# DeltaNet convolution: taps read from the projection's PSUM bank, history columns added apart, PSUM banks split 3 and 5

**Trace summary.** The page is one execution under the profiler, slowest core; times in us unless marked ns, Lnnn a source line. Parts: engine busy times, 40 slices in busy tenths (PEclk is TensorE's granted clock), DMA queues, the critical chain, the costliest instruction groups (busy, mean ns, idle before and its releaser), DMA issues.

```text
span 2151.8 us, 41416 instructions; the slowest of 8 cores (2136.2 to 2151.8 us)
## 1 busy us (share of the span) xinstructions
PE 1784.2 (83%) x10611; PEld 987.9 (46%) x10611; DVE 1567.2 (73%) x2843; ACT 1450.7 (67%) x2521; POOL 331.6 (15%) x484
## 2 busy tenths in 40 slices
PE   3788778888888887667688989898966899999998
PEld 2556657465656566223232222222222455555554
DVE  3788887969696776465677877888834767878766
ACT  4877778777878685456569999999923534444444
POOL 3431231324232342000002000000020100010000
PEclk9788998999999898788889999999988899999999
DMA  8501011010100022211107000000089822142131
GB/s 180 88 12 60 21 41 50 11 51 10 41 11 2 21 43 38 59 49 35 35 3 127 1 1 1 1 1 1 1 181 266 164 90 88 60 112 81 69 99 60
DMA packets 60323, 121.87 MB, mean 57 GB/s; under 512 B 22850, under 2 KB 32066, under 8 KB 58052
## 3 DMA queue, kind: packets, MB, share of 16 engines
q1 hardware_dynamic: 39652, 92.46, 14.0%
q0 software_dynamic: 20448, 26.76, 8.4%
HBM read 108.21 MB, written 33.55 MB: 66 GB/s over the span
## 4 chain that ended last, share of the span: by engine, by line
PE 53%; DVE 14%; ACT 13%; issue 12%; DMA 4%; POOL 1%; SPq 1%; DVEq 1%; ACTq 0%; POOLq 0%
PE upps L1087 12%; PE downps L1099 7%; PE pO L1033 7%; PE slot L1012 5%; ACT PT L1368 4%; PE projps L769 4%; DVE acc L1491 3%; PE coreps L874 3%; PE coreps L868 3%; PE dfps L971 3%; DMA xr<-xl 3%; PE dfv L986 2%; DVE PaP L1673 2%; PE coreps L871 2%; DVE raw L1685 1%
## 5 line engine op out<-in xcount | busy, mean ns | idle before, releaser
L1368 ACT ACTIVATE PT<-slot 128x1024 bf16<-128x1024 f32 x368 | 343.5, 1047 | 7.3 <-PE slot L1012 6.7
L1417 ACT ACTIVATE uacc<-upps,pp_s 128x384 f32<-128x384 f32 (+1 forms) x264 | 165.4, 635 | 251.6 <-PE upps L1087 242.7
L1733 DVE SCALAR_TENSOR_TENSOR uacc<-upps,pp_s,uacc 128x384 f32<-128x384 f32 (+1 forms) x528 | 270.7, 568 | 32.0 <-ACT uacc L1417 31.6
L1033 PE MATMUL pO<-PT,Vd 128*128 128x512 bf16 (+3 forms) x832 | 243.2, 374 | 20.1 <-DVE raw L1685 17.7
L1491 DVE SCALAR_TENSOR_TENSOR acc<-stg,pp_s,acc 128x512 f32<-128x512 f32 (+1 forms) x252 | 220.7, 884 | 8.6
L769 PE MATMUL projps<-xnT,wbuf 128*128 128x512 bf16 (+2 forms) x832 | 211.2, 403 | 8.2 <-ACT rsb L1205 3.8
L1673 DVE TENSOR_TENSOR PaP<-PaP,PT 128x1024 bf16<-128x1024 bf16 x240 | 175.5, 731 | 22.0 <-ACT PT L1368 2.4
L1012 PE MATMUL slot<-qTd,kTd 64*128 64x512 bf16 (+3 forms) x832 | 159.0, 374 | 26.7 <-ACT PT L1368 24.5
L1099 PE MATMUL downps<-Wd,act 128*128 128x512 bf16 x704 | 155.4, 382 | 3.4 <-DVE act L1743 3.4
L1087 PE MATMUL upps<-hnT,wup 128*128 128x386 bf16 (+1 forms) x1056 | 155.7, 309 | 2.0 <-DVE uacc L1733 2.0
L1087 PE MATMUL upps<-hnT,wbuf 128*128 128x386 bf16 (+1 forms) x864 | 130.9, 313 | 21.2 <-SPq L721 19.7
(11 more groups left out here) (228 smaller groups left out, 3480.6 us busy)
## 6 DMA issues: line engine op xcount, KB each, us to landing
out<-ht SPq DMA_DIRECT2D x48, 512.0 KB, 4.4
ht<-out SPq DMA_DIRECT2D x32, 512.0 KB, 4.0
xt<-xl SPq DMA_DIRECT2D x22, 512.0 KB, 4.0
xs<-xnT SPq DMA_DIRECT2D x8, 1024.0 KB, 4.0
xr<-xl SPq DMA_DIRECT2D x16, 512.0 KB, 6.0
wbuf<-w_in POOLq DMA_DIRECT2D x56, 128.0 KB, 3.9
Wd<-w_down POOLq DMA_DIRECT2D x22, 256.0 KB, 14.7
wup<-w_up POOLq DMA_DIRECT2D x16, 352.0 KB, 22.7
```

What stands on the lines that cost most here:

```text
L1033: ins = P.matmul(pO[:, m * 512 + off:(m + 1) * 512], lhsT=Vd[:, kb * 512 + hp * 128:kb * 512 + (hp + 1) * 128], rhs=PT[p % NPT][:, m * 512 ...
L1368: A.activation(out=PT[p % NPT][:], in_=slot(("S", p))[:], func=AF.Exp, scale=0.125).then_inc(at_act.sem, 1)
L1417: A.activation(out=uacc[n % 3][w][:, 0:N], in_=up_ps[(2 * n + w) % 6][:, 2:N + 2], func=AF.Identity, scale=pp[:, wc + 2:wc + 3], bias=pp[: ...
L1733: V.scalar_tensor_tensor(out=uacc[n % 3][w][:, 0:N], in0=up_ps[(2 * n + w) % 6][:, j:j + N], scalar=pp[:, wc + j:wc + j + 1], in1=uacc[n % ...
```

**Timings so far.**

| | before |
|---|---|
| median of 3 runs | 2166.68 us (2165.48 to 2242.93) |
| the profiled execution | 2154.57 us, its slowest core's span 2151.8 us |
| spans of the 8 cores | 2136.2 to 2151.8 us |
| granted TensorE clock, mean of the span | 0.925 to 0.931 of full speed |
| TensorE (matmul) busy | 1784.2 us, 83% of the span |
| VectorE busy | 1567.2 us, 73% |
| ScalarE busy | 1450.7 us, 67% |
| GpSimd busy | 331.6 us, 15% |

**Task.**

```python
def causal_dwconv(x, w, b=None):
    K, C = w.shape
    y = lax.conv_general_dilated(
        x, w[:, None, :].astype(x.dtype), window_strides=(1,), padding=[(K - 1, 0)],
        dimension_numbers=('NWC', 'WIO', 'NWC'), feature_group_count=C)
    return y if b is None else y + b.astype(x.dtype)
...
        proj = rms_norm(h, norm1_w[l]) @ w_in[l]
        dq, dk, dv, dz, da, db, fq, fk, fv = jnp.split(proj, IN_SPLITS, axis=-1)
        qkv = jax.nn.silu(causal_dwconv(jnp.concatenate([dq, dk, dv], axis=-1), dn_conv_w[l]))
        cq, ck, cv = jnp.split(qkv, (DN_QK, 2 * DN_QK), axis=-1)
        q_a = l2_norm(cq.reshape(B_, S_, DN_HEADS, DN_HEAD_K))
        k_a = l2_norm(ck.reshape(B_, S_, DN_HEADS, DN_HEAD_K))
        v_a = cv.reshape(B_, S_, DN_HEADS, DN_HEAD_V)
        ...
        o_a = gated_delta_rule(q_a, k_a, v_a, g_a, beta_a).astype(h.dtype)
```

**Modification.** The copy to SBUF is gone, and so is the buffer `stg`. ScalarE's instruction on the projection now multiplies by the last tap's weight and writes the accumulator; VectorE adds the other three taps and reads the projection's PSUM bank for each, shifted by one, two and three columns. A projection's bank is thus held until `t3` and not until `st`. The history's share in a tile's first three columns is worked out apart: ScalarE saves the last three columns of each projection (`ho`), GpSimd makes of them one sum for four channel groups in five small instructions (`c0` to `c4`), and VectorE adds it to three columns (`t4`). The eight PSUM banks of the stage are split 3 for projections and 5 for chunks in place of 2 and 6, and the list scheduler is given the new steps and estimates, so that it may give another order.

```diff
-    halo = sb(ph, "halo", [128, 12 * 3], F32)
-    stg = bufs(ph, "stg", 3, [128, 515], F32)
-    acc = bufs(ph, "acc", 6, [128, 512], F32)
+    halo = bufs(ph, "halo", 2, [128, 12 * 3], F32)
+    front = bufs(ph, "front", 2, [128, 12 * 3], F32)
+    part = sb(ph, "part", [128, 12 * 2], F32)
+    NACC = 6
+    acc = bufs(ph, "acc", NACC, [128, 512], F32)
...
-    proj_ps = banks(ph, "projps", 2)
-    core_ps = banks(ph, "coreps", 6)
+    proj_ps = banks(ph, "projps", 3)
+    core_ps = banks(ph, "coreps", 5)
...
+    def has_front(tt, cc):
+        return tt > 0 and cc in tile_chains(tt - 1) and not first_col(tt, cc)
+    def last_tap(tt, cc):
+        return ("t4" if has_front(tt, cc) else "t3", tt, cc)
...
-    plan = Plan({"proj": 2, "core": 6})
+    plan = Plan({"proj": 3, "core": 5})
...
-            stg_free = [("t3",) + old3, ("ho",) + old3] if old3 else []
-            acc_free = [(("si",) if old6[1] in VC else ("mu",)) + old6] if old6 else []
-            step(("pj", tt, cc), "pe", 2100 * f, at, [("xnT", 4 * tt + 3)] + ahead + stg_free, banks=[("proj", [("st", tt, cc)])])
-            if N == 512:
-                step(("hi", tt, cc), "pool", 350, at, [("ho", tt - 1, cc)] + stg_free)
-            step(("st", tt, cc), "act", 600 * f, at, [("pj", tt, cc)] + stg_free)
-            step(("ho", tt, cc), "pool", 250, at, [("st", tt, cc), ("hi", tt, cc)])
-            step(("t0", tt, cc), "dve", 490 * f, at + 0.1, [("st", tt, cc), ("hi", tt, cc)] + acc_free)
+            acc_free = [(("si",) if old[1] in VC else ("mu",)) + old] if old else []
+            keep = [("ho", tt, cc)] if tt < 7 else []
+            step(("pj", tt, cc), "pe", 2100 * f, at, ahead, banks=[("proj", [("t3", tt, cc)] + keep)])
+            step(("st", tt, cc), "act", 600 * f, at, [("pj", tt, cc)] + acc_free)
+            if keep:
+                step(("ho", tt, cc), "act", 200, at, [("st", tt, cc), ("c3", tt - 1, cc // 4)])
+            if cc % 4 == 0 and has_front(tt, cc):
+                before = [("ho", tt - 1, cc + i_) for i_ in range(4)] + [("t4", tt - 2, cc + i_) for i_ in range(4)]
+                for j in range(5):
+                    step(("c%d" % j, tt, cc // 4), "pool", 280, at - 1, [("c%d" % (j - 1), tt, cc // 4)] if j else before)
             for j in range(1, 4):
-                step(("t%d" % j, tt, cc), "dve", 750 * f, at + 0.1, [("t%d" % (j - 1), tt, cc)])
+                step(("t%d" % j, tt, cc), "dve", 740 * f, at + 0.1, [("t%d" % (j - 1), tt, cc)] if j > 1 else [("st", tt, cc)] + keep)
+            if has_front(tt, cc):
+                step(("t4", tt, cc), "dve", 110, at + 0.1, [("t3", tt, cc), ("c4", tt, cc // 4)])
...
     def act_st(tt, cc):
...
-        signal(A.activation(out=stg[n % 3][:, p0 + 3:515], in_=proj_bank("pj", tt, cc)[:, p0:512], func=AF.Copy), "st", tt, cc)
+        signal(A.activation(out=acc[n % NACC][:, c0:512], in_=proj_bank("pj", tt, cc)[:, c0:512], func=AF.Identity, scale=pp[:, wc:wc + 1]), "st", tt, cc)
+    def act_ho(tt, cc):
+        A.wait_ge(*done("pj", tt, cc))
+        if has_front(tt - 1, cc):
+            A.wait_ge(*done("c3", tt - 1, cc // 4))
+        signal(A.activation(out=halo[tt % 2][:, cc * 3:cc * 3 + 3], in_=proj_bank("pj", tt, cc)[:, 509:512], func=AF.Copy), "ho", tt, cc)
...
     def dve_tap(j, tt, cc):
...
-            signal(V.tensor_scalar(out=ac[:, c0:512], in0=sg[:, c0:512], scalar1=pp[:, wc:wc + 1], scalar2=None, op0=ALU.mult), "t0", tt, cc)
-            signal(V.scalar_tensor_tensor(out=ac[:, c0:512], in0=sg[:, c0 + j:512 + j], scalar=pp[:, wc:wc + 1], in1=ac[:, c0:512], op0=ALU.mult, op1=ALU.add), "t%d" % j, tt, cc)
+        if j == 4:
+            V.wait_ge(*done("t3", tt, cc))
+            V.wait_ge(*done("c4", tt, cc // 4))
+            signal(V.tensor_tensor(out=ac[:, 0:3], in0=ac[:, 0:3], in1=front[tt % 2][:, cc * 3:cc * 3 + 3], op=ALU.add), "t4", tt, cc)
+            return
+        if j == 1:
+            V.wait_ge(*done("st", tt, cc))
+            if tt < 7:
+                V.wait_ge(*done("ho", tt, cc))
+        else:
+            V.wait_ge(*done("t%d" % (j - 1), tt, cc))
+        wc = 16 + cc * 4 + 3 - j
+        lo = max(c0, j)
+        signal(V.scalar_tensor_tensor(out=ac[:, lo:512], in0=proj_bank("pj", tt, cc)[:, lo - j:512 - j], scalar=pp[:, wc:wc + 1], in1=ac[:, lo:512], op0=ALU.mult, op1=ALU.add), "t%d" % j, tt, cc)
...
-    def pool_hi(tt, cc):
...
-        signal(G.tensor_copy(out=stg[n % 3][:, 0:3], in_=halo[:, cc * 3:cc * 3 + 3]), "hi", tt, cc)
-    def pool_ho(tt, cc):
...
-        signal(G.tensor_copy(out=halo[:, cc * 3:cc * 3 + 3], in_=stg[conv_n[tt, cc] % 3][:, 512:515]), "ho", tt, cc)
+    def pool_front(j, tt, g):
+        h = halo[(tt - 1) % 2][:, g * 12:g * 12 + 12].rearrange("p (c t) -> p c t", t=3)
+        o = front[tt % 2][:, g * 12:g * 12 + 12].rearrange("p (c t) -> p c t", t=3)
+        w = pp[:, 16 + g * 16:32 + g * 16].rearrange("p (c j) -> p c j", j=4)
+        q = part[:, g * 8:g * 8 + 8].rearrange("p (c t) -> p c t", t=2)
+        if j == 0:
+            for cc in range(4 * g, 4 * g + 4):
+                G.wait_ge(*done("ho", tt - 1, cc))
+                if tt >= 2 and has_front(tt - 2, cc):
+                    G.wait_ge(*done("t4", tt - 2, cc))
+            signal(G.tensor_tensor(out=o, in0=h, in1=w[:, :, 0:1].broadcast_to([128, 4, 3]), op=ALU.mult), "c0", tt, g)
+            return
+        G.wait_ge(*done("c%d" % (j - 1), tt, g))
+        if j == 1:
+            ins = G.tensor_tensor(out=q, in0=h[:, :, 1:3], in1=w[:, :, 1:2].broadcast_to([128, 4, 2]), op=ALU.mult)
+        elif j == 2:
+            ins = G.tensor_tensor(out=o[:, :, 0:2], in0=o[:, :, 0:2], in1=q, op=ALU.add)
+        elif j == 3:
+            ins = G.tensor_tensor(out=q[:, :, 0:1], in0=h[:, :, 2:3], in1=w[:, :, 2:3], op=ALU.mult)
+        else:
+            ins = G.tensor_tensor(out=o[:, :, 0:1], in0=o[:, :, 0:1], in1=q[:, :, 0:1], op=ALU.add)
+        signal(ins, "c%d" % j, tt, g)
```

More of the change, by code:

```diff
@@ L404, in build_program @@
             n = conv_n[tt, cc]
-            old3 = convs[n - 3] if n >= 3 else None
-            old6 = convs[n - 6] if n >= 6 else None
-            stg_free = [("t3",) + old3, ("ho",) + old3] if old3 else []
-            acc_free = [(("si",) if old6[1] in VC else ("mu",)) + old6] if old6 else []
-            step(("pj", tt, cc), "pe", 2100 * f, at, [("xnT", 4 * tt + 3)] + ahead + stg_free, banks=[("proj", [("st", tt, cc)])])
-            if N == 512:
-                step(("hi", tt, cc), "pool", 350, at, [("ho", tt - 1, cc)] + stg_free)
@@ L412, in build_program @@
-            step(("st", tt, cc), "act", 600 * f, at, [("pj", tt, cc)] + stg_free)
-            step(("ho", tt, cc), "pool", 250, at, [("st", tt, cc), ("hi", tt, cc)])
-            step(("t0", tt, cc), "dve", 490 * f, at + 0.1, [("st", tt, cc), ("hi", tt, cc)] + acc_free)
+            old = convs[n - NACC] if n >= NACC else None
+            acc_free = [(("si",) if old[1] in VC else ("mu",)) + old] if old else []
+            keep = [("ho", tt, cc)] if tt < 7 else []
+            step(("pj", tt, cc), "pe", 2100 * f, at, ahead, banks=[("proj", [("t3", tt, cc)] + keep)])
@@ L415, in build_program @@
             for j in range(1, 4):
-                step(("t%d" % j, tt, cc), "dve", 750 * f, at + 0.1, [("t%d" % (j - 1), tt, cc)])
+                step(("t%d" % j, tt, cc), "dve", 740 * f, at + 0.1, [("t%d" % (j - 1), tt, cc)] if j > 1 else [("st", tt, cc)] + keep)
+            if has_front(tt, cc):
+                step(("t4", tt, cc), "dve", 110, at + 0.1, [("t3", tt, cc), ("c4", tt, cc // 4)])
             if cc in VC:
                 m = v_n[tt, cc]
-                step(("si", tt, cc), "act", 630, at + 0.2, [("t3", tt, cc)] + ([("vT",) + vs[m - 2]] if m >= 2 else []), table="silu")
+                step(("si", tt, cc), "act", 630, at + 0.2, [last_tap(tt, cc)] + ([("vT",) + vs[m - 2]] if m >= 2 else []), table="silu")
@@ L423, in build_program @@
                 m = qk_n[tt, cc]
-                step(("si", tt, cc), "act", 630 * f, at + 0.2, [("t3", tt, cc)], table="silu")
+                step(("si", tt, cc), "act", 630 * f, at + 0.2, [last_tap(tt, cc)], table="silu")
                 step(("q2", tt, cc), "pool", 1300 * f, at + 0.2, [("si", tt, cc)] + ([("nm",) + qks[m - 2]] if m >= 2 else []))
@@ L908, in pe_W @@
         if c == 0:
-            P.wait_ge(pool_setup, 3)
+            P.wait_ge(pool_setup, 2)
         else:
@@ L1179, in act_st @@
         c0 = first_col(tt, cc)
-        p0 = c0 - 3 if c0 else 0
+        wc = 16 + cc * 4 + 3
         A.wait_ge(*done("pj", tt, cc))
-        if n >= 3:
-            A.wait_ge(*done("t3", *convs[n - 3]))
-            A.wait_ge(*done("ho", *convs[n - 3]))
-        signal(A.activation(out=stg[n % 3][:, p0 + 3:515], in_=proj_bank("pj", tt, cc)[:, p0:512], func=AF.Copy), "st", tt, cc)
+        if n >= NACC:
+            A.wait_ge(*done("si" if convs[n - NACC][1] in VC else "mu", *convs[n - NACC]))
```

(54 more changed lines are left out.)

**Forecast.** The DeltaNet stage was taken as bound by three nearly even engine loads and the latency between them, TensorE slightly ahead. Some 30 us gained less about 6 given back made 24 us less, 2143 us, 8 times in 10 between 2108 and 2178.

**Outcome.** New time over old: 1.0039, so close to no change.

The changed kernel took 2171.58 us in the median of 20 runs (2161.02 to 2289.72) beside 2166.08 us (2152.65 to 2297.07, 20 runs) before it. The ratio is 1.0039, with a 95% interval of 1.0021 to 1.0056: slower, by about 8 us, where 24 us less were forecast. The time lies inside the stated range of 2108 to 2178 us and within 2% of before; its direction is the other one. Some executions of either kernel were disturbed by a lower clock on one die or both and left out of the ratio; they make the high ends of those ranges.

The account below looks back on a forecast made before the run.

Parts of the forecast that it names:

- What VectorE sheds: VectorE in the DeltaNet stage: about 70 us net, from first tap 46 and other taps roughly 40, against 14 for new adds.
- The long taps: VectorE's taps, long ones put down to SBUF shared with GpSimd; reading PSUM would take roughly 40 us off 252 taps.
- What of it reaches the end: DeltaNet stage: a third of VectorE's 70 us, some 30 us, reaches the end through the shorter path from projection to key.
- ScalarE: under-sized: ScalarE in the DeltaNet stage: projection instruction stays near 595 ns, 72 small saves add 16 us, load rises to about 574.
- about 6 us to be given back: Chunk rounds in the DeltaNet stage: each takes three banks, five are left, so two chunks cannot share such a round; 6 us.
- The strongest way to the other side: DeltaNet stage: five chunk banks serialise inverses, longer-held projection banks stall TensorE; 1 us or more per chunk, ending near 2200 us.

**Why the prediction was wrong.**

**The main cause.** The change took one of six PSUM banks from the chunks and gave it to the projections, and behind the last projection, where only chunks are left, that made the stage's tail 25 us longer (78.5 us before, 103.2 after, mean of eight cores), more than the 18 us by which the last projection had come earlier. Giving the idle projection banks to the chunks in that tail alone brought it back to 79.2 us and the kernel to 0.9937 of the time before. In the whole stage the two parts of the change are not independent. The split alone, with the old taps, costs 34.8 us at the stage's end (1.0159 of the time before); the new taps then give 28.5 us back. Taken in the other order, the new taps alone change nothing (0.3 us later) and the split then costs 6.0 net: it gains 17.3 us ahead of the last projection, where the new taps need the third bank, and loses 23.3 in the tail.

The stage thus ends 6.3 us later, which is most of the measured 0.39%, about 8 us. The rest lies behind the stage, where the code is the same. The traces show more there: in all six kernels with the new taps the mean span of the cores grew by 3.5 to 8.7 us more than their first stage did (8.7 in the changed kernel), and in the one with the split alone by 1 us less. Why was not followed up.

**Why the time still lay in the stated range.** The range of 2108 to 2178 us and the chance of 0.73 for within 2% hold the measured 2171.58 us. They do so because two effects of 18 and 25 us nearly cancel, not because the forecast had them both right.

**What VectorE sheds: right.** The forecast was about 70 us. Before, VectorE spent 220.7 us on 252 taps and 44.1 on the 84 first ones; after, 180.8 on 252 taps and 17.2 on the 72 small adds, so 67 us less. The long taps went away as argued: with two SBUF operands the longest took 2317 ns, with one of them in PSUM 752. The trace before also shows what made them long: of its 240 taps of 512 columns on the slowest core 119 ran at the same time as a GpSimd instruction and took 1078 ns in the mean, the other 121 never more than 754; after the change 127 ran beside GpSimd and none took more than 752. The Trainium skill (GPSIMD Engine Reference, Specifications) says that GpSimd shares its SBUF interfaces with VectorE and that instructions with two SBUF inputs contend. The trace agrees: GpSimd's squares of 512 columns fell from 1213 to 1039 ns in the mean too.

**What of it reaches the end: not refuted, but tied to the split.** A third of VectorE's relief, through the shorter path from a projection to its key, some 30 us, was forecast. 28.5 us was measured, old taps against new taps, both with three banks for projections and five for chunks. That the number is so near is partly luck, since the old taps suffer from this split more than the new ones do. With 61 us of extra VectorE instructions, which also held each bank longer, the stage was 38.1 us longer. But this gain needs the third projection bank. With the new taps and the old split the kernel took 1.001 of the time before (0.9975 to 1.0045): VectorE was light, but a projection's bank was held through three taps, and the last projection came at 781 us where it had come at 782 before.

**ScalarE: under-sized.** The forecast kept its instruction at 595 ns and added 16 us for the small saves. The saves took 12.6 us, but the instruction with a weight per partition took 692 ns in place of 595, about 8 us over 84, and the new order has ten more table loads of 1283 ns in the stage (99 before, 109 after), 13 us. From 80 to 800 us its load rose by 30 us from slowest core to slowest core, by 26 in the mean of eight, not by 16. The Trainium skill (ScalarE: Activation LUTs, What ACT_TABLE_LOAD costs) gives about 93 ns for each per-partition pointer operand; the trace shows 97. This was not the loss: with the new taps and all of this ScalarE work, but the banks at two and six, the kernel was level with before.

**The step that failed: "about 6 us to be given back" for the chunks' banks.** The mechanism was named, that rounds of two chunks no longer stand together when each holds three banks and only five are left. The term was several times too small. In the tail alone five banks cost 19.1 us with the old taps and 23.3 with the new ones, and 24.0 came back when only there the three idle projection banks were given to the chunks; with the old taps the split cost 34.8 us in all. That the split's net cost with the new taps is 6.0 us does not bear the term out: there the 17.3 us that the third projection bank gains stand against it, which the forecast did not count apart. The forecast gave no working for its 6 us, and its rows on the engines end at 800 us. The tail begins at 782 us and holds four or five chunks and nothing else; there the stage takes as long as the chain of their rounds, and how many rounds can run side by side counts for most. With the banks given back in the tail the kernel took 0.9937 of the time before (0.9914 to 0.9959), 14 us faster, where the forecast had said 24 for the whole change.

**The clock adds to it, at least in part as a consequence.** In the longer tail TensorE's granted clock fell earlier: in a window from 800 to 820 us on the same core it was 0.77 of full speed in place of 1.00, and near its lower level of 1.2 GHz from 820 us on, in place of 840. Matmuls that did no useful work held it at 1.00 and won 7 us of the tail's 25, net of their own cost; eight banks brought it back to 1.00 in that window without them. How much of the 24 us won by the banks came through the clock, no run separates. The Trainium skill (TensorE: Matmul & The Clock Gate, What's actually happening) says that activity releases the throttle; the trace agrees.

**The strongest way to the other side had the mechanism.** It said that five chunk banks serialise the inverses and that projection banks held for longer stall TensorE, 32 us or more beyond all gains, near 2200 us. Both showed: the first in the tail, the second where only two projection banks were left to the new taps. But the loss beyond all gains was 8 us. Only without the gain of the new taps, with the split alone, did the kernel come near that size, 1.0159 of the time before or 34 us. The forecast had both halves in hand, and set the smaller price beside the larger gain.

**Left open.** Why the split alone also delays the last projection, by 15.7 us, was not taken apart: with the number of banks the scheduler's whole order changes, and no run changes one without the other. The same holds for the tail: eight banks there also mean another order.

**What to carry to other kernels.**

When a change moves a buffer from one user to another, price it where the loser works alone, at the stage's end above all: read that stretch's rows, not the average of the stage. A lighter engine is worth what the resource that it now holds for longer allows; here 28.5 us with three banks and nothing with two. So test two such changes alone and together: one price for each need not exist. A static split of banks can be changed when one user has finished: that one edit turned 0.4% slower into 0.6% faster.

**What the runs showed of the hardware.**

A ScalarE instruction on 512 PSUM columns took 692 ns with its scale read per partition and 595 ns as a plain copy. The convolution's taps on VectorE, on 509 to 511 columns with one operand in PSUM, never took more than 753 ns on any core, beside GpSimd or not. With both operands in SBUF, on 512 columns, all 60 of the slowest core that took more than 760 ns, up to 2317, ran at the same time as a GpSimd instruction. An add on three columns with both operands in SBUF took 156 ns in the median and 239 in the mean on the slowest core, with a longest of 1148: the 55 that met no GpSimd instruction took at most 164, and all 14 above 200 met one.
